# Moving the layer-1 weight casts into the layer-0 loop, and reordering two later stages, in a two-layer encoder trunk on eight cores

### Which function is being tuned?

```python
def even_layer(x, g, w_in, conv_w, pool_w, pool_scale, w_out):
    p = jnp.einsum('bsd,de->bse', rmsnorm(x, g), w_in)          # 1024 -> 6144
    a_h, a_b, a_c, a_z, b_v, b_z = jnp.split(p, EVEN_SPLITS, axis=-1)
    y_a = short_conv_mixer(a_h, a_b, a_c, conv_w) * jax.nn.silu(a_z)
    y_b = multiscale_pool_mixer(b_v, pool_w, pool_scale) * jax.nn.silu(b_z)
    return x + jnp.einsum('bse,ed->bsd', jnp.concatenate([y_a, y_b], -1), w_out)

def odd_layer(x, g, w_in, sgu_norm_g, sgu_ws, sgu_bs, fnet_w, w_out):
    p = jnp.einsum('bsd,de->bse', rmsnorm(x, g), w_in)          # 1024 -> 5120
    c_u, c_v, c_z, d_f, d_z = jnp.split(p, ODD_SPLITS, axis=-1)
    y_c = chunked_sgu(c_u, c_v, sgu_norm_g, sgu_ws, sgu_bs) * jax.nn.silu(c_z)
    y_d = fourier_mixer(d_f, fnet_w) * jax.nn.silu(d_z)         # 2-D DFT over positions and channels
    return x + jnp.einsum('bse,ed->bsd', jnp.concatenate([y_c, y_d], -1), w_out)
```

### What was edited?

The prologue casts w_in0 and w_out0 alone. The other two matrices are cut into 224 blocks of 128x256, and 14 of them are loaded, cast on ScalarE and stored after B1 of each layer-0 unit, through two buffers. In layer 1 the eight SGU blocks, which stood ahead of the d_z projection, are put one behind each of its eight output blocks. In the last phase the second half of fc_O (the final norm and its stores) becomes fc_O2, emitted after fc_D.

```diff
-            for src, dst, R, C in ((w_in0, wb_in0, D, 6144), (w_out0, wb_out0, 2048, D),
-                                   (w_in1, wb_in1, D, 5120), (w_out1, wb_out1, 2048, D)):
+            for src, dst, R, C in ((w_in0, wb_in0, D, 6144), (w_out0, wb_out0, 2048, D)):
...
+            wc_f = [sbt(ph, "wc_f%d" % i, [128, 256], F32) for i in range(2)]
+            wc_b = [sbt(ph, "wc_b%d" % i, [128, 256], BF16) for i in range(2)]
...
+            for src, dst, R, C in ((w_in1, wb_in1, D, 5120), (w_out1, wb_out1, 2048, D)):
+                for rb in range(R // 128):
+                    for c0 in range(0, C, 256):
+                        cast_jobs.append((src, dst, rb, c0))
...
+            def do_casts(n):
+                for _ in range(n):
...
+                    src, dst, rb, c0 = cast_jobs[cj[0]]
+                    b = cj[0] % 2
+                    cj[0] += 1
+                    S.emit("sp", lambda e, b=b, src=src, rb=rb, c0=c0: e.dma_start(
+                        out=wc_f[b][:], in_=src[rb * 128:(rb + 1) * 128, c0:c0 + 256]), writes=[Owc_f[b]], dsem="wcl%d" % b)
+                    S.emit("act", lambda e, b=b: e.activation(out=wc_b[b][:], in_=wc_f[b][:], func=AF.Copy),
+                           reads=[Owc_f[b]], writes=[Owc_b[b]])
+                    S.emit("pool", lambda e, b=b, dst=dst, rb=rb, c0=c0: e.dma_start(
+                        out=dst[rb * 128:(rb + 1) * 128, c0:c0 + 256], in_=wc_b[b][:]), reads=[Owc_b[b]], dsem="wcs%d" % b)
+            per_unit = (len(cast_jobs) + NU - 1) // NU
...
                 B1(i)
+                do_casts(per_unit)
                 if i >= 1:
                     S2E(i - 1)
                 B2(i)
...
-            def inproj_tm1(i, chunk, evac):
+            def inproj_tm1(i, chunk, evac, after=None):
...
                     evac(bk, ob, r)
+                    if after is not None:
+                        after(r)
...
-                for ck in range(8):
+                def sgu_ck(ck):
...
-                    inproj_tm1(i, 8 + half, ev_dz)
+                    inproj_tm1(i, 8 + half, ev_dz, after=lambda r, half=half: sgu_ck(half * 4 + r))
...
+
+            def fc_O2(u):
                 S.emit("dve", lambda e: e.tensor_scalar(out=ssf[:], in0=ssf[:], scalar1=1.0 / D, scalar2=EPS, op0=ALU.mult, op1=ALU.add),
...
                 fc_D(u)
+                if u >= 1:
+                    fc_O2(u - 1)
             fc_O(NU - 1)
+            fc_O2(NU - 1)
```

More of the change, by code:

```diff
@@ L548, in S2M @@
                            reads=[Oxr[xb]], dsem="x1st%d" % xb)
+            wc_f = [sbt(ph, "wc_f%d" % i, [128, 256], F32) for i in range(2)]
+            wc_b = [sbt(ph, "wc_b%d" % i, [128, 256], BF16) for i in range(2)]
+            Owc_f = [Obj("wc_f%d" % i) for i in range(2)]
+            Owc_b = [Obj("wc_b%d" % i) for i in range(2)]
+            cast_jobs = []
+            for src, dst, R, C in ((w_in1, wb_in1, D, 5120), (w_out1, wb_out1, 2048, D)):
+                for rb in range(R // 128):
+                    for c0 in range(0, C, 256):
+                        cast_jobs.append((src, dst, rb, c0))
+            cj = [0]
+            def do_casts(n):
+                for _ in range(n):
+                    if cj[0] >= len(cast_jobs):
+                        return
+                    src, dst, rb, c0 = cast_jobs[cj[0]]
[8 more added lines that the diff above has]
+            per_unit = (len(cast_jobs) + NU - 1) // NU
             An(0, x_d, g0r, Oc)
@@ L779, in L1A @@
                     for r in range(4):
-                        S.emit("pe", lambda e, r=r, ck=ck, h=h, bk=bk: e.matmul(
+                        S.emit("pe", lambda e, r=r, bk=bk: e.matmul(
                             out=bk[:, r * 128:(r + 1) * 128], lhsT=VN[:, r, ck * 128:(ck + 1) * 128], rhs=wsv[:, h, :],
                             start=True, stop=True), reads=[OVN[r], Oc], writes=[ob], inc=(r == 3))
-                    S.emit("dve", lambda e, ck=ck, h=h, b=b, bk=bk: e.scalar_tensor_tensor(
+                    S.emit("dve", lambda e, bk=bk: e.scalar_tensor_tensor(
                         out=TM[b][:], in0=bk[:], scalar=sgug[:, ck:ck + 1], in1=bsv[:, h, :], op0=ALU.mult, op1=ALU.add),
                         reads=[ob, Oc], writes=[OTM[b]])
-                    S.emit("dve", lambda e, ck=ck, b=b: e.tensor_tensor(out=YC[:, ck, :], in0=TM[b][:], in1=GC[:, ck, :], op=ALU.mult),
+                    S.emit("dve", lambda e: e.tensor_tensor(out=YC[:, ck, :], in0=TM[b][:], in1=GC[:, ck, :], op=ALU.mult),
                            reads=[OTM[b], OGC], writes=[OYC[ck]])
-                if lim < 3:
-                    return
                 for half in range(2):
```

### What does the profiler show before the change?

The page is one execution under the profiler, slowest core; times in us unless marked ns, Lnnn a source line. Parts: engine busy times, 40 slices in busy tenths (PEclk is TensorE's granted clock), DMA queues, the critical chain, the costliest instruction groups (busy, mean ns, idle before and its releaser), DMA issues. The chain is left out here.

```text
span 5183.2 us, 62412 instructions; the slowest of 8 cores (5138.6 to 5183.2 us)
## 1 busy us (share of the span) xinstructions
PE 4085.6 (79%) x19776; PEld 1933.0 (37%) x19776; DVE 2197.6 (42%) x4158; ACT 1437.5 (28%) x2941; POOL 299.1 (6%) x500
## 2 busy tenths in 40 slices
PE   0029999999999999994699899899889764876676
PEld 0014444444444444441344444344444311544343
DVE  1113555555555555544333433443343332355445
ACT  2223222222222222220333333333333232222222
POOL 1100000000000000000000000000000132000000
PEclk9999999999999999997899999999999887788888
DMA  9964555555555555543565555555555587344543
GB/s 320 324 196 155 179 179 181 185 179 180 186 179 179 184 190 183 179 163 102 189 194 167 173 180 188 173 168 195 167 178 175 164 265 235 127 173 157 179 170 138
DMA packets 577520, 955.98 MB, mean 184 GB/s; under 512 B 25136, under 2 KB 418864, under 8 KB 571696
## 3 DMA queue, kind: packets, MB, share of 16 engines
q1 hardware_dynamic: 512432, 735.91, 45.0%
q0 software_dynamic: 64768, 216.07, 11.2%
HBM read 735.86 MB, written 216.01 MB: 184 GB/s over the span
## 5 line engine op out<-in xcount | busy, mean ns | idle before, releaser
L378 PE MATMUL bk<-s_hT,s_ring 128*128 128x512 bf16 x6144 | 1368.8, 386 | 111.6 <-ACT s_hT L366 51.8
L378 PEld LDWEIGHTS bk<-s_hT,s_ring 128*128 128x128 bf16 x6144 | 608.0, 99 | 867.4 <-issue 171.8
L695 PE MATMUL bk<-s_ringb,s_hTb 128*128 128x512 bf16 x3072 | 693.8, 388 | 44.6 <-ACT s_junkb L729 44.6
L695 PEld LDWEIGHTS bk<-s_ringb,s_hTb 128*128 128x128 bf16 x3072 | 305.3, 100 | 424.1 <-issue 82.5
L540 PE MATMUL bk<-s_ring,s_YT 128*128 128x512 bf16 x2048 | 453.2, 380 | 10.2 <-DVE s_YT L524 9.6
L682 PE MATMUL bk<-s_hTb,s_ringb 128*128 128x512 bf16 x2048 | 446.1, 380 | 1.3 <-ACT s_hTb L670 1.3
L363 PE MATMUL bk<-s_ident,s_hb 128*128 128x128 bf16 x512 | 33.3, 224 | 343.7 <-DVE s_hb L353 343.5
L540 PEld LDWEIGHTS bk<-s_ring,s_YT 128*128 128x128 bf16 x2048 | 199.1, 98 | 263.6 <-issue 32.9
L682 PEld LDWEIGHTS bk<-s_hTb,s_ringb 128*128 128x128 bf16 x2048 | 200.8, 98 | 244.0 <-issue 3.5
L983 PE MATMUL bk<-s_MCb,s_Tt 128*128 128x128 bf16 x1024 | 151.1, 373 | 141.6 <-DVE s_YDT L1010 140.9
L366 ACT ACTIVATE s_hT<-bk 128x1024 bf16<-128x1024 bf16 x64 | 65.5, 1024 | 686.2 <-PE bk L363 681.6
(11 more groups left out here) (138 smaller groups left out, 4501.5 us busy)
## 6 DMA issues: line engine op xcount, KB each, us to landing
s_ring<-wb_in SPq DMA_DIRECT2D x192, 1024.0 KB, 5.7
s_ringb<-wb_in SPq DMA_DIRECT2D x160, 1024.0 KB, 5.3
s_ring<-wb_out SPq DMA_DIRECT2D x64, 1024.0 KB, 5.4
s_wf<-w_in SPq DMA_DIRECT2D x40, 1024.0 KB, 22.8
s_xn<-x SPq DMA_DIRECT2D x16, 2048.0 KB, 13.1
s_xr<-x SPq DMA_DIRECT2D x64, 512.0 KB, 8.8
X<-s_xr POOLq DMA_DIRECT2D x64, 512.0 KB, 7.1
s_xnb<-X SPq DMA_DIRECT2D x16, 2048.0 KB, 12.2
```

Source lines behind the costliest of these rows:

```text
L378: S.emit("pe", lambda e, k=k, ec=ec, bk=bk: e.matmul(out=bk[:], lhsT=sv[:, k, ec * 128:(ec + 1) * 128], rhs=hT[p][:, k, :], start=(k == 0) ...
L695: S.emit("pe", lambda e, k=k, r=r, bk=bk: e.matmul(out=bk[:], lhsT=hT[p][:, k, r * 128:(r + 1) * 128], rhs=sv[:, k, :], start=(k == 0), st ...
```

### How fast was the old version?

| what | value |
|---|---|
| times of two runs | 5182.41 and 5520.09 us (median 5351.25 us) |
| the profiled execution | 5184.79 us |
| its span, slowest core | 5183.2 us (cores 5138.6 to 5183.2 us) |
| TensorE matmul busy | 4085.6 us, 79% |
| VectorE, ScalarE, GpSimd busy | 42%, 28%, 6% |
| mean granted TensorE clock | 0.930 |
| a ScalarE evacuation of 128x512 (L706) | 597 ns |

### What happened to the run time?

The edit cost 5.0% of the run time.

| kernel | us | ratio to before |
|---|---|---|
| before | 5175.93 to 5187.2 | 1 |
| after | 5434.16 to 5450.28 | 1.0504, 95% interval 1.0484 to 1.0525 |

The change is slower by 5.0%.

The account below looks back on a forecast made before the run. The prediction took TensorE to bound the layer-0 loop and DMA the casting prologue; 5183 - 137 - 28 - 75 - 30 + 370 + 60 = 5343 us. It predicted 5340 us, 8 in 10 between 5210 and 5480.

Parts of the forecast that it names:

- a gap of 23 us: Layer 0, between B1 and B2: TensorE idles some 23 us per unit, five turns plus weight load, 370 us lost.
- The clock: 60 us forecast: Layer 0: the clock sinks after the gaps between B1 and B2, an estimated loss of 60 us.
- the case on the other side: Layer 0: turns take 2.2 us, the 46.8 us wait after B1 disappears, stalls cost 230 us, clock holds; about 5145 us.
- the deferred norm: Last phase: deferring the final norm frees YDT (140.9 us of waits) but delays fc_C's evacuations; 75 us gained.
- 30 us of clock: Clock gain from fewer gaps, named after the deferred norm: perhaps 30 us more.
- The SGU interleave: 28 us forecast: Layer 1: one block of eight matmuls (1.8 us) ahead of the wait for VN, 6.5 us per unit; about 28 us gained.
- The prologue: 137 us forecast: Casting prologue: w_in1 and w_out1 leave it, 29.4 MB read and 14.7 MB written at 325 GB/s; 137 us gained.

### Why the direction was right and the size was not

**The main cause.** The change is 5.0% slower because 14 small casts per unit stand on ScalarE directly behind the last evacuation of B1 and run there as a chain through two buffers, about 30 us long, ahead of everything that B2 needs. With the casts alone moved, layer 0 took 2591.7 instead of 2145.4 us, 446 us more, against 138.5 us saved in the prologue (first matmul at 204.7 instead of 343.2 us). TensorE's waits for weights, scalings and casts, which are this gap under three names, make 481.2 us (184.9 + 178.0 + 118.3). Of these, 13.9 us are the wait for the first weights of the layer, which the kernel before has too (13.0 us); the other 467 us are the gaps, 29.2 us in each of 16 units. Moving nothing but the casts to GpSimd, loads, stores and bytes unchanged, took the full change from a ratio of 1.050 to 0.965, some 440 us.

**Order, not load.** The added traffic and ScalarE's added 84 us of casts were not the cause. With the same casts on ScalarE, but one at a time among the blocks of layer 0, the kernel took 5058.6 us, 2.3% less than the kernel before. Nor was SyncE's queue alone: with five of B2's six weight loads put ahead of the cast loads the ratio was 1.065, because TensorE then filled its eight banks and waited 34 us for ScalarE instead. And with the casts on GpSimd the weights still stood behind 14 cast loads, but the burst began 26 us before B1 ended, and TensorE waited 1 us. The late start behind ScalarE's evacuations is what makes the burst stand bare. How much of its length is due to there being only two buffers is open: no kernel with more of them was run. The Trainium skill, Perfetto Trace Analysis (Tensor Engine Instruction), says that ScalarE, VectorE and GpSimd are strictly first in, first out; the trace agrees: SyncE had issued the first two cast loads 40 us before B1 ended, and the first cast followed 0.5 us after the start of B1's last evacuation, not before.

**What the prediction said of it: a gap of 23 us, 370 us in all, from turns of 3.4 us.** The mechanism held, the turn was too short: the gaps made 467 us, 97 us more than the forecast. In a unit of the casts-alone kernel six turns took 26.65 us (699.39 to 726.04), 4.4 us each, so that the first weight load left 23.0 us after the first cast, where the prediction had 17; and every turn ended with the landing of a 64 KB store, 2.9 us in the median; the loads landed in 2.7 us. The Trainium skill, DMA: Bandwidth & Descriptors (Anatomy of one DMA), gives a fixed 2.0 us for a transfer issued by GpSimd, whatever its size; by its formula a 64 KB store would take 2.15 us, an estimate, and the trace's 2.9 us is longer. The first weight load after the gap also took longer than the assumed 5.7 us: issued at 722.42 us, it let TensorE start at 729.20 us, 6.8 us later. The gap in that unit was 30.5 us.

**The clock: 60 us forecast, for which the prediction gave no row, 22 us found.** In the gap of one unit the granted clock was 0.57, and in the first 10.8 us after it 0.79, between the two levels of 1.2 and 2.4 GHz; then it was 1.00 again. The input projection's matmuls were busy 1390.8 instead of 1368.8 us.

**What the prediction left out of its sum: a wait that the gap swallowed.** Before, TensorE waited 46.8 us in layer 0 for B2's first evacuations, behind the scalings. In the casts-alone kernel 1.3 us of that wait are left, since the scalings run just as the weights arrive. The prediction named this only for the case on the other side. Gap, clock and this wait together make 467 + 22 - 46 = 443 us, near the 446 us measured; forecast were 370 + 60 = 430. That the forecast for layer 0 came this close is luck: a gap too small by 97 us, a clock loss too large by 38 and a wait left out nearly cancel.

**The step that failed: the deferred norm, 75 us, and 30 us of clock with it.** The prediction expected that emitting the final norm after fc_D would free TensorE from about half of its wait for YDT (the results of fc_D, a stage of the DFT in the last phase, which VectorE moves out of PSUM), and that fewer gaps would raise the clock. With the layer-1 reorderings alone the last phase went from 787.1 to 770.9 us, 16 us (by the medians of the eight cores from 782.4 to 766.3 us, also 16). No gain of clock beside it can be seen: the mean was 0.930 before and 0.934 with them, and TensorE's matmuls were busy 4085.6 and 4091.5 us. The prediction saw that the norm would delay VectorE's evacuations in fc_C, but counted 75 of the 140.9 us as gained all the same. In fact VectorE's 8.9 us of norm stayed whole between two pieces of work that TensorE depends on: TensorE no longer waited 140.9 us for YDT, but 119.5 us for PQT (the results of fc_C, the stage ahead of fc_D, here of the next unit), after 36 of 64 matmuls of fc_C. Moving work within the queue of an engine that TensorE waits for on both sides moves the wait, and saves only what TensorE can do ahead of it.

**The SGU interleave: 28 us forecast, 27 us found** (1625.6 to 1598.7 us), by the reason given, one output block in front of the wait for VN: with the layer-1 reorderings alone that wait fell from 104.8 us in 55 waits of at most 4.0 us to 77.1 us in 47 of at most 2.1 us.

**The prologue: 137 us forecast, 138.5 us found.** The 44.1 MB at the 325 GB/s that the prediction names are 136 us, not 137, which changes nothing.

Put together: 137 + 28 + 75 + 30 = 270 us of gain were forecast against 430 us of loss, 3%; found were 138.5 + 27 + 16 = 182 us against 446 us, which makes 264 us, where the kernels as a whole differed by about 256 us or 5%. Of the 104 us between the two sums (264 and 160) 89 are the deferred norm and the clock in layer 1, and 16 are layer 0.

### What carries over to other kernels?

Work that is to run beside a loop needs a place in the queues, not only idle time: here a chain of small transfers through two buffers cost its full latency to whatever stood behind it and was needed before the chain had ended, on the engine and on the queue that issues its loads. Put it on an engine with nothing behind it that the bottleneck needs, or one piece at a time between the blocks. And before a gain is booked for work deferred on an engine, look for what the bottleneck waits for next on that same engine.

### What was not expected of the hardware?

GpSimd cast a 128x256 float32 block to bf16 in 406 ns, ScalarE in 413 ns: for this small copy the idle engine was no slower. And a 1 MB weight load that had landed in 5.7 us in the median of before took 11.1 us in that of the casts alone (10.7 us in after), though less was moved per second in layer 0 (167 GB/s from 400 to 2550 us, against 179 GB/s in the loop of before). The likely reason, argued and not tested by itself: loads that are issued together after a gap share the engines, which moved 354 GB/s in the first 10.8 us after it. With five of these loads put ahead of the casts the median was 6.4 us.
